# A triangular inverse applied last, and turned in 32x32 blocks by VectorE

## What was changed

Before, `Nn` is the matrix of the keys' products (`Tt`) turned by TensorE and copied out of the banks by ScalarE, `PT` is `Nn` times `DT`, and the right side is multiplied by the inverse of the diagonal blocks first (`t0`, `t1`). After, VectorE turns `DT` in 32x32 blocks into `Nn` (`dturn`), `PT` is that times `Tt` as it stands, the series is applied to the right side itself, and the inverse of the diagonal blocks is applied last (`ud0`, `ud1`). The steps around the end of a group move by one place.

```diff
-        PE_STEP = {"cur": {5: ("kk",), 10: ("nturn",), 11: ("qsum",), 15: ("qk",), 18: ("tails",), 19: ("vturn",),
-                           27: ("pt",), 28: ("pt0",), 29: ("pe0",), 30: ("pf0",), 31: ("s1",)},
-                   "prev": {0: ("ks",), 1: ("t1",), 2: ("pt1",), 3: ("pe1",), 4: ("pf1",), 5: ("o1",), 7: ("osum", "sct")},
+        PE_STEP = {"cur": {5: ("kk",), 11: ("qsum",), 15: ("qk",), 18: ("tails",), 19: ("vturn",),
+                           27: ("pt",), 28: ("pt0",), 29: ("pe0",), 30: ("pf0",), 31: ("ud0",)},
+                   "prev": {0: ("s1",), 1: ("ks",), 2: ("pt1",), 3: ("pe1",), 4: ("pf1",), 5: ("ud1",), 6: ("o1",), 7: ("sct",), 8: ("osum",)},
...
-        ACT_STEP = {"cur": {1: ("exps",), 5: ("kcopy",), 10: ("qsq",), 11: ("ncopy",), 12: ("qroot",),
-                            19: ("stage",), 20: ("vcopy",), 27: ("t0c",), 29: ("f0c",), 31: ("s1c",)},
-                    "prev": {0: ("o0c",), 1: ("t1c",), 3: ("f1c",), 6: ("osq",), 7: ("oroot",), 8: ("sct",)},
+        ACT_STEP = {"cur": {1: ("exps",), 5: ("kcopy",), 10: ("qsq",), 12: ("qroot",),
+                            19: ("stage",), 20: ("vcopy",), 29: ("f0c",)},
+                    "prev": {0: ("u0c",), 1: ("s1c",), 2: ("o0c",), 3: ("f1c",), 6: ("u1c",), 7: ("osq",), 8: ("sct", "oroot")},
...
-        DVE_STEP = {"cur": {5: ("lt",), 13: ("qn",), 16: ("qkt",), 27: ("mask",), 28: ("e0",),
+        DVE_STEP = {"cur": {5: ("lt",), 13: ("qn",), 16: ("qkt",), 27: ("dturn", "mask"), 28: ("e0",),
                             29: ("ktok",), 30: ("u0",), 31: ("next_exponents",)},
-                    "prev": {0: ("r",), 2: ("e1",), 4: ("u1",), 6: ("s2",), 9: ("o",)},
+                    "prev": {1: ("r",), 2: ("e1",), 4: ("u1",), 7: ("s2",), 10: ("o",)},
...
-                elif slot == "nturn":
...
-                    for c in range(NCH):
-                        for s in heads:
-                            m = pe.transpose(B[5 + c][:, s], Tt[:, c, s], ident[:, :])
-                    m.then_inc(g["nturned"], 1)
...
                 elif slot == "pt":
...
                     pe.wait_ge(g["dt_in"], gr * 64 + 64)
+                    pe.wait_ge(g["dn"], gr + 1)
                     for c in range(NCH):
-                        for i, s in enumerate(heads):
-                            m = mm(B[4 + c][:, s], Nn[:, c, s], DT[:, 4 * c + i, :])
+                        for s in heads:
+                            m = mm(B[4 + c][:, s], Nn[:, c, s], Tt[:, c, s])
                     m.then_inc(g["pt"], 1)
-                    for i, s in enumerate(heads):
-                        m = mm(B[6][:, s], DT[:, i, :], vTok[:, 0, i, :])
-                    m.then_inc(g["t0"], 1)
...
+                elif slot == "ud0":
+                    pe.wait_ge(g["u0"], gr + 1)
+                    for i, s in enumerate(heads):
+                        m = mm(B[4][:, s], DT[:, i, :], Tt[:, 0, s])
+                    m.then_inc(g["ud0"], 1)
                 elif slot == "s1":
-                    pe.wait_ge(g["u0"], gr + 1)
+                    pe.wait_ge(g["u0c"], gr + 1)
                     for s in heads:
-                        mm(B[5][:, s], Nn[:, 0, s], Tt[:, 0, s])
-                        m = mm(B[6][:, s], Tt[:, 0, s], QK[:, 0, s])
+                        mm(B[5][:, s], Nn[:, 0, s], cs[:, 0, s])
+                        m = mm(B[6][:, s], cs[:, 0, s], QK[:, 0, s])
                     m.then_inc(g["s1"], 1)
...
-                elif slot == "ncopy":
-                    act.wait_ge(g["nturned"], gr + 1)
-                    act.activation(Nn[:, 0, :], bank[5][:, :], ACT.Copy)
-                    act.activation(Nn[:, 1, :], bank[6][:, :], ACT.Copy).then_inc(g["ncopied"], 1)
...
+                elif slot == "u0c":
+                    act.wait_ge(g["ud0"], gr + 1)
+                    act.activation(cs[:, 0, :], bank[4][:, :], ACT.Copy).then_inc(g["u0c"], 1)
+                elif slot == "u1c":
+                    act.wait_ge(g["ud1"], gr + 1)
+                    act.activation(cs[:, 1, :], bank[7][:, :], ACT.Copy).then_inc(g["u1c"], 1)
...
+                elif slot == "dturn":
+                    dve.wait_ge(g["dt_in"], gr * 64 + 64)
+                    dve.transpose(Nn[:, :, :].rearrange("p c t -> p (c t)"), DT[:, :, :].rearrange("p m t -> p (m t)")).then_inc(g["dn"], 1)
```

More of the change, by code:

```diff
@@ L263, in trunk @@
             "kk", "ksq", "klog", "klen", "qsq", "qsum", "qlog", "qroot", "qn", "qk", "qkt",
[L264 to L267, removed]
+            "rows", "gb", "expo", "dt", "kcopied", "lt",
+            "blk_stored", "blk_in", "solved", "sol_stored", "dt_in", "dn", "vturned", "vcopied", "pt", "masked",
+            "pt0", "e0", "pe0", "f0c", "pf0", "u0", "ud0", "u0c", "s1", "s1c", "ks", "r",
+            "pt1", "e1", "pe1", "f1c", "pf1", "u1", "ud1", "u1c", "o1", "s2", "stored",
             "osq", "osum", "olog", "oroot", "o")}
@@ L741, in gdn @@
                 heads = [slice(i * CH, i * CH + CH) for i in range(4)]
+                vflat = vTok[:, :, :, :].rearrange("p c i v -> p c (i v)")
                 def apply(out, vec_, c):
@@ L772, in gdn @@
                     m.then_inc(g["qk"], 1)
-                elif slot == "nturn":
[L774 to L777, removed]
-                    for c in range(NCH):
-                        for s in heads:
-                            m = pe.transpose(B[5 + c][:, s], Tt[:, c, s], ident[:, :])
-                    m.then_inc(g["nturned"], 1)
                 elif slot == "tails":
-                    pe.wait_ge(g["ncopied"], gr + 1)
                     pe.wait_ge(silu_done, 4 * gr + 4)
@@ L788, in gdn @@
                     pe.wait_ge(g["qkt"], gr + 1)
+                    pe.wait_ge(g["kcopied"], gr + 1)
+                    if gr > 0:
+                        pe.wait_ge(sct_staged, gr)
                     for c in range(NCH):
@@ L796, in gdn @@
                     pe.wait_ge(g["dt_in"], gr * 64 + 64)
+                    pe.wait_ge(g["dn"], gr + 1)
                     for c in range(NCH):
-                        for i, s in enumerate(heads):
-                            m = mm(B[4 + c][:, s], Nn[:, c, s], DT[:, 4 * c + i, :])
+                        for s in heads:
+                            m = mm(B[4 + c][:, s], Nn[:, c, s], Tt[:, c, s])
                     m.then_inc(g["pt"], 1)
-                    for i, s in enumerate(heads):
-                        m = mm(B[6][:, s], DT[:, i, :], vTok[:, 0, i, :])
-                    m.then_inc(g["t0"], 1)
                 elif slot == "pt0":
                     pe.wait_ge(g["masked"], gr + 1)
-                    pe.wait_ge(g["t0c"], gr + 1)
-                    apply(B[7], cs, 0).then_inc(g["pt0"], 1)
+                    apply(B[7], vflat, 0).then_inc(g["pt0"], 1)
                 elif slot == "pe0":
@@ L824, in gdn @@
                     m.then_inc(g["ks"], 1)
-                elif slot == "t1":
+                elif slot == "pt1":
                     pe.wait_ge(g["r"], gr + 1)
[L827 to L832, removed]
+                    apply(B[4], vflat, 1).then_inc(g["pt1"], 1)
                 elif slot == "pe1":
@@ L838, in gdn @@
                     apply(B[4], cs, 1).then_inc(g["pf1"], 1)
-                elif slot == "o1":
+                elif slot == "ud1":
                     pe.wait_ge(g["u1"], gr + 1)
                     for i, s in enumerate(heads):
+                        m = mm(B[7][:, s], DT[:, 4 + i, :], Tt[:, 1, s])
+                    m.then_inc(g["ud1"], 1)
+                elif slot == "o1":
+                    pe.wait_ge(g["u1c"], gr + 1)
+                    for i, s in enumerate(heads):
                         mm(B[7][:, s], S[:, i, :], EG[:, gr % 2, i, :], True, False)
-                        mm(B[7][:, s], Tt[:, 1, s], QK[:, 1, s], False, True)
-                        m = mm(B[4][:, s], Nn[:, 1, s], Tt[:, 1, s])
+                        mm(B[7][:, s], cs[:, 1, s], QK[:, 1, s], False, True)
+                        m = mm(B[4][:, s], Nn[:, 1, s], cs[:, 1, s])
                     m.then_inc(g["o1"], 1)
@@ L1121, in gdn @@
                     m.then_inc(g["vcopied"], 1)
[L1122 to L1127, removed]
+                elif slot == "f0c":
+                    act.wait_ge(g["pe0"], gr + 1)
+                    act.activation(cs[:, 0, :], bank[6][:, :], ACT.Copy).then_inc(g["f0c"], 1)
+                elif slot == "f1c":
+                    act.wait_ge(g["pe1"], gr + 1)
+                    act.activation(cs[:, 1, :], bank[5][:, :], ACT.Copy).then_inc(g["f1c"], 1)
+                elif slot == "u0c":
[4 more added lines that the diff above has]
+                    act.activation(cs[:, 1, :], bank[7][:, :], ACT.Copy).then_inc(g["u1c"], 1)
                 elif slot == "s1c":
@@ L1470, in gdn @@
                         if c == 1 and gr > 0:
-                            dve.wait_ge(g["o1"], gr)
+                            dve.wait_ge(g["ud1"], gr)
                         for i, s in enumerate(heads):
```

(4 more changed lines are left out.)

## The computation

```python
A = where(strict, beta[:, None] * (k @ k.T) * decay, 0)
rhs = concat([v * beta[:, None], k * (beta * exp(G))[:, None]])
sol = triangular_solve(eye + A, rhs)          # u, w
u_new = u - w @ S
o = (q * exp(G)) @ S + (q @ k.T * decay) @ u_new
S = S * exp(G_last) + (k * exp(G_last - G)).T @ u_new
```

## Where the time went without the edit

| | |
|---|---|
| median of 3 runs | 2583.14 us (2583.01 to 2584.31) |
| the profiled execution's own time | 2588.41 us |
| span of the profiled execution | 2586.7 us |
| TensorE busy | 2546.2 us (98%) |
| VectorE busy | 1662.3 us (64%) |
| ScalarE busy | 1321.6 us (51%) |
| share of the matmuls of the weight stream and its like (line 700) in the chain that ended last | 91% |
| TensorE's waits for VectorE's `wlo` in the first 920 us | 4.2 us, 2 times |
| TensorE's waits for the transfer into `DT` | 3.8 us, once |
| a ScalarE copy of one bank into `cs` (128x512) | 0.60 us |

### Profiler output for the unedited kernel

How to read it: one execution, slowest core, us unless ns; L and a number is a source line. 1 busy time by engine, 2 the same in 40 slices (tenths; PEclk the granted TensorE clock), 3 DMA queues, 4 the chain that set the end, 5 groups by cost and what they waited for, 6 DMA issues and landing times.

```text
span 2586.7 us, 50475 instructions
## 1 busy us (share of the span) xinstructions
PE 2546.2 (98%) x20848; PEld 2525.4 (98%) x20848; DVE 1662.3 (64%) x2862; ACT 1321.6 (51%) x2013; POOL 510.2 (20%) x912
## 2 busy tenths in 40 slices
PE   8999999999999999999999999999999999999997
PEld 7999999999999999999999999999999999999997
DVE  5767777686777765433365566566776656776665
ACT  6545646464655644333244344445665545665664
POOL 1527163452716340000000000200110000110100
PEclk8999999999999999999999999999999999999999
DMA  7656565555656556677755566757986768986563
GB/s 210 180 146 192 144 174 154 160 167 155 183 147 176 152 164 196 177 211 213 205 167 180 179 200 200 242 178 250 320 277 216 220 189 254 311 283 189 167 204 116
DMA packets 445718, 507.38 MB, mean 196 GB/s; under 512 B 21329, under 2 KB 423914, under 8 KB 443066
## 3 DMA queue, kind: packets, MB, share of 16 engines
q1 hardware_dynamic: 417072, 415.43, 53.1%
q0 software_dynamic: 27840, 88.53, 11.3%
q10 hardware_dynamic: 578, 0.19, 0.0%
HBM read 478.16 MB, written 26.49 MB: 195 GB/s over the span
## 4 chain that ended last, share of the span: by engine, by line
PE 92%; DVE 2%; DMA 2%; POOL 1%; ACT 1%; issue 1%; DVEq 0%; POOLq 0%; ACTq 0%
PE bank L700 91%; DMA raw<-in_w_ffn_down 1%; DVE wlo L1364 1%; POOL sol L555 1%; POOL prod L552 1%; ACT whi L1033 1%; DMA raw<-in_w_ple_gate 0%; PE bank L791 0%; PE bank L780 0%; DMA blk<-blk_scratch 0%; ACT sqr L1272 0%; DMA DT<-sol_scratch 0%; DVE xlo L1404 0%; ACT xhi L1332 0%; PE bank L724 0%
## 5 line engine op out<-in xcount | busy, mean ns | idle before, releaser
L700 PE MATMUL bank<-xhi,whi 128*128 128x264 f32 x5520 | 1591.9, 288 | 7.2 <-DVE wlo L1364 4.2
L700 PE MATMUL bank<-xlo,whi 128*128 128x264 f32 x5520 | 1569.0, 284 | 0.0
L700 PE MATMUL bank<-xhi,wlo 128*128 128x264 f32 x5520 | 1566.5, 284 | 0.0
L1364 DVE TENSOR_TENSOR wlo<-raw,whi 128x1024 fp32r<-128x1024 f32 x828 | 1013.5, 1231 | 727.6 <-ACT whi L1033 726.9
L1033 ACT ACTIVATE whi<-raw 128x1024 fp32r<-128x1024 f32 x828 | 872.5, 1057 | 810.9 <-PE bank L700 743.6
L700 PEld LDWEIGHTS bank<-xhi,whi 128*128 128x128 f32 x5520 | 1041.8, 189 | 10.3 <-issue 6.6
L700 PEld LDWEIGHTS bank<-xlo,whi 128*128 128x128 f32 x5520 | 1042.5, 189 | 2.0 <-issue 1.9
L700 PEld LDWEIGHTS bank<-xhi,wlo 128*128 128x128 f32 x5520 | 1039.3, 188 | 0.0
L700 PE MATMUL bank<-ahi,whi 128*128 128x264 f32 x704 | 200.1, 284 | 2.5 <-DVE wlo L1364 2.5
L700 PE MATMUL bank<-ahi,wlo 128*128 128x264 f32 x704 | 200.1, 284 | 0.0
L700 PE MATMUL bank<-alo,whi 128*128 128x264 f32 x704 | 199.7, 284 | 0.0
(11 more groups left out here) (306 smaller groups left out, 1827.4 us busy)
## 6 DMA issues: line engine op xcount, KB each, us to landing
raw<-in_w_in SPq DMA_DIRECT2D x356, 512.0 KB, 4.1
raw<-in_w_ffn_gate SPq DMA_DIRECT2D x88, 512.0 KB, 5.2
raw<-in_w_ffn_up SPq DMA_DIRECT2D x88, 512.0 KB, 4.7
raw<-in_w_ffn_down SPq DMA_DIRECT2D x96, 384.0 KB, 3.5
raw<-in_w_gdn_out SPq DMA_DIRECT2D x64, 512.0 KB, 3.5
chunkS<-in_state_gdn POOLq DMA_DIRECT2D x16, 1024.0 KB, 7.4
raw<-in_w_sconv_out SPq DMA_DIRECT2D x32, 512.0 KB, 3.5
raw<-in_w_o SPq DMA_DIRECT2D x32, 512.0 KB, 4.4
```

The costliest lines, as they stand in the source:

```text
L700: return pe.matmul(out, lhsT, rhs, start=start, stop=stop)
L1364: dve.tensor_tensor(wlo[:, at_ % SPLIT, :, :], raw[:, at_ % RAW, :, :], f32(whi[:, at_ % SPLIT, :, :]), ALU.subtract).then_inc(lo_ready, 1)
```

## Measured

Change in run time: +0.77%.

The changed kernel takes 2602.91 us (median of 4 runs, 2600.86 to 2606.86), against 2583.35 us for the kernel before beside it (2583.01 to 2584.31). The ratio is 1.0077, 95% interval 1.006 to 1.0094: slower by 19.6 us.

What follows compares the result with a forecast made beforehand. TensorE, busy 98% of the span, was taken to bound the kernel where the change acts. Losses of 0.9 + 0.1 + 0.4 less 0.8 us a group, 4 us over seven, plus 1.8 us in the first, gave 2589 us, range 2582 to 2598.

Steps and rivals of the forecast that it cites:

- The turns of TensorE gain 0.79 us a group: On TensorE, ahead of the next piece: the eight turns of `nturn` go, a gain of 0.79 us a group.
- The turn of VectorE costs as much as a split, 1.2 us, and `pt` waits 0.9 us for it: At `pt`: `dturn`, behind its step's split, takes an estimated 1.2 us, so TensorE waits 0.9 us a group.
- The mask and `e0` come later, 0.1 us: Behind VectorE's turn: the mask, and with it `e0`, comes later, adding 0.1 us a group.
- `s1` waits 0.4 us for the copy `u0c`: At `s1` on TensorE: ScalarE's copy `u0c`, behind two silus and a split, causes 0.4 us of wait a group.
- The rest of the moved steps costs nothing: At the other steps moved one place: no loss was counted, and no term was written for them.
- The first group loses 1.8 us behind the transfer into `DT`: First group: the gain vanishes in TensorE's 3.8 us wait for `DT`, the turn comes behind it; 1.8 us lost.
- The strongest way to the other side: Turn in half the split's time or less, copy ready: 0.79 us a group gained, about 2577.5 us; faster by over 0.2%: 0.1.

## Review

### Why the prediction was right in direction and far too small in size

The main cause of the measured 19.6 us is that two steps on VectorE now end later than TensorE reaches what needs them: the split of weight piece 15, behind a chain that starts at the output sums, and the new block turn, behind the split of its own step. With only the output step `o` moved out of that chain the kernel took 2591.4 us, with only the turn moved one place ahead 2593.8 us, and with both 2584.5 us, against 2582.1 us for the kernel before beside these three. As changed it took 2602.9 us against 2583.4 us. The excess over the kernel before thus falls from 19.6 us to 9.4, 11.7 and 2.4 us. From one group to the next the split costs 1.4 us and the turn 0.95 us, from start to start; the smaller waits that the change brings (0.8 us) and the turns that it leaves out (0.79 us) cancel.

**The turns of TensorE gain 0.79 us a group.** The length was right, the gain was not had. The saved time lay in front of piece 15, whose `wlo` came at a time that TensorE doesn't set. With the eight turns a group put back and thrown away the changed kernel took 2600.7 us, and the time from one group's `pt` to the next one's stayed (116.68 against 116.71 us). With `o` out of the way the same turns put back cost 0.85 us a group. This was a step of the sum that failed: it took every microsecond off TensorE as gained.

**The turn of VectorE costs as much as a split, 1.2 us, and `pt` waits 0.9 us for it.** Right. All eight take 1.24 us, and the matmul waits 0.80 us idle, 0.95 us from start to start. Moving the turn into VectorE's idle time in the step ahead took 9.1 us off (7.9 us by the excess over the kernel before). The estimate of its length came from another VectorE operation on 128x1024 values. The Trainium skill, Vector Engine (DVE) Microarchitecture Reference, 3.8 The reshape front-end and per-opcode configuration, describes a 32x32 array pipelined to one element a cycle and lane, which makes a turn one pass over its elements (an estimate from that rate); the trace agrees, with 1.24 us against the split's 1.23 us.

**The mask and `e0` come later, 0.1 us.** The size is 0.4 us from start to start, and the reason given was wrong: with the turn moved ahead, `pe0` still waits 0.17 us for `e0`. What brought it, as far as the traces go, is that the products `t0` (0.81 us) no longer stand behind `pt`. The prediction let them cancel against the products with the inverse that come later, but they left a stretch that now ends in a wait. VectorE, which has mask, a convolution and a split in front of `e0`, ends it as long after the start of `pt` as it did (8.85 against 8.77 us), and TensorE comes to `pe0` 0.8 us sooner. No run put those products back, so this is read and not tested.

**`s1` waits 0.4 us for the copy `u0c`.** Right: 0.38 us from start to start in the group that was measured, and up to 0.4 us among the waits of the weight loads.

**The rest of the moved steps costs nothing.** This was never written as a term, and it is the step that cost most. The second product with the inverse needs a copy, so `o1`, the sums, the roots and `o` all went one place back. The sum looked for waits only at steps whose partners had changed. But the roots begin a chain of 19.4 us that goes through ScalarE and VectorE to the split of piece 15 of the next group, and TensorE's way there had become 4.0 us shorter, mainly by one piece (3.0 us) and by the turns (0.79 us), where only 3.1 us were to spare. The move alone, in the kernel before, took 2585.4 us against 2582.1 us, with waits of 0.2 to 0.3 us at that piece. In the changed kernel the same waits are 1.0 to 1.3 us, and the stretch of four pieces around them is 1.38 us longer.

**The first group loses 1.8 us behind the transfer into `DT`.** Not seen as such. The transfer is late in some executions and not in others. In the profiled execution of before TensorE waited 3.8 us for it; in the run that moved only the output steps, which is the same kernel up to there, it did not wait at its first `pt` and reached it at 136.2 instead of 140.35 us. Of the six profiled executions with the turn on VectorE, four waited 0.8 to 0.9 us at the first `pt`, about as in any other group, and two waited 2.6 and 3.1 us. The forecast added a term to a median of 2583.1 us that stood on a wait of one execution of 2588.4 us.

Summed anew: from the start of one group's `pt` to the next one's the changed kernel loses 0.95 us at the turn, 0.40 us at `e0`, 0.38 us at `s1` and 1.38 us at piece 15, and the turns left out give 0.79 us back. That is 2.3 us a group, where 0.6 us was forecast; 1.4 us of the difference is the term at piece 15 that the sum did not have, and 0.3 us is `e0`. Seven such spacings (116.71 against 114.37 us) make 16.4 us by the trace, against the 4 us that were forecast. About 3 us are left up to the 19.6 us of the medians. Some 0.5 us is the last group's own waits. In the profiled executions more came from waits in the down projection and in the last gate's stage, and these changed from run to run (for `wlo`, 0.7 to 2.5 us at one and the same place in the kernels with the change; for a ScalarE copy, none to 1.9 us). In the execution with 1.9 us, ScalarE had itself sat idle 2.29 us until a piece of the gate's weights had landed. Whether the change makes these waits longer was not tested.

**The strongest way to the other side** asked for a turn in half the split's time and an early copy. Neither came: the turn takes as long as the split, and `s1` waits for the copy in each group. Even with the turn moved to where TensorE hardly waits for it, and `o` out of the chain, the kernel is at best level with before (ratio 1.001, interval 1.0 to 1.0019), because the waits for `e0` and `u0c` eat what the turns give.

### What to carry to other kernels

Where TensorE is 98% busy, time taken off it is a gain only up to the next wait, and that wait may belong to a chain that starts and ends far from the edited steps. For each chain through the other engines note how much later TensorE needs its end than it is there, and take off from it whatever the change takes out of TensorE in between; here 3.1 us to spare met 4.0 us taken, and a chain that the move had made longer.

Moving a step by one place is a change of its own, also when it has no more work in it. Price it like the others: follow what it releases until the chain meets TensorE again. And compare a median with a median: a wait that stands in one profiled execution once, not in every group, may be that execution's alone. So may what follows it: look at every group's spacing and not only at the mean.

### What the runs showed of the hardware that was not expected

VectorE turns 128x1024 float32 values in 32x32 blocks in 1.24 us, in all eight groups within 4 ns, which is the time of its subtraction over as many values.

The transfer of the inverse into `DT` lands close to where it is used: with the turn one place ahead VectorE sat idle 1.90 us until it came (in the fourth group), and in one group of the kernel with both moves TensorE still waited 0.35 us for the turn.

After TensorE had sat idle for 3.8 us ahead of the first `pt`, the granted clock was 0.50 (1.2 GHz) from 141.3 to 144.5 us, and the work from there to the next piece took 1.7 us more than in the later groups. Wait and lower clock together are 5.5 us, about what the profiled execution of before has over its kernel's median. With only the turn moved ahead, a wait of 3.09 us at the same place was followed by the same fall, from 138.3 to 141.5 us.
